# Decoder layer on 8 cores: norms by ln and exp, convolution read from PSUM, weight splits in fixed slots

**Trace summary.** One profiled execution on the slowest core, in us unless ns is written; L12 is line 12 of the kernel. 1 busy time (PEld: TensorE's weight loads), 2 busy tenths in 40 slices (PEclk: granted clock), 3 DMA queues, 4 the chain that ended last, 5 costly groups with the idle time before them and its releaser, 6 DMA issues.

```text
span 223.6 us, 6272 instructions; the slowest of 8 cores (220.7 to 223.6 us)
## 1 busy us (share of the span) xinstructions
PE 210.0 (94%) x2670; PEld 202.6 (91%) x2670; DVE 189.2 (85%) x357; ACT 155.1 (69%) x249; POOL 29.2 (13%) x56
## 2 busy tenths in 40 slices
PE   7699999899999999999999999999999998999980
PEld 7689998899697999999989999999999997999970
DVE  2446899999988998885989999999979899899755
ACT  3301693999799287315299899899968995888540
POOL 1000220000000000000012141615445111000000
PEclk9799999999999999999999999999999999999996
DMA  5999999999999999999999999999999999993002
GB/s 126 288 312 335 361 311 350 344 341 343 343 333 331 373 275 311 341 275 306 315 309 306 311 315 337 327 331 340 334 341 349 327 347 318 337 328 147 0 3 96
DMA packets 11021, 66.07 MB, mean 295 GB/s; under 512 B 1365, under 2 KB 2158, under 8 KB 3568
## 3 DMA queue, kind: packets, MB, share of 16 engines
q1 hardware_dynamic: 10848, 65.65, 89.1%
q10 hardware_dynamic: 144, 0.01, 0.0%
HBM read 64.44 MB, written 1.21 MB: 294 GB/s over the span
## 4 chain that ended last, share of the span: by engine, by line
PE 58%; DVE 18%; DMA 14%; ACT 4%; issue 2%; SPq 1%; DVEq 0%; ACTq 0%
PE PS L799 14%; PE PS L804 13%; PE PS L806 13%; PE PS L805 13%; DMA W<-in_every 8%; DMA Xp<-in_every 7%; DVE Wl L507 5%; DVE cc L743 2%; ACT Pm L364 2%; PE PS L911 2%; PE PS L928 1%; DVE ssum L727 1%; DVE tmp L516 1%; DVE ssum L562 1%; PE PS L897 1%
## 5 line engine op out<-in xcount | busy, mean ns | idle before, releaser
L507 DVE SCALAR_TENSOR_TENSOR Wl<-W,Wh 128x2048 f16<-128x2048 f32 x40 | 91.9, 2305 | 3.6 <-ACT Wh L317 3.6
L317 ACT ACTIVATE Wh<-W 128x2048 f16<-128x2048 f32 x40 | 75.1, 1900 | 6.4 <-DMA W<-in_every 6.4
L799 PE MATMUL PS<-H,W 128*128 128x131 f32 (+1 forms) x608 | 73.4, 280 | 3.9 <-DMA W<-in_every 2.8
L799 PEld LDWEIGHTS PS<-H,W 128*128 128x128 f32 x608 | 71.3, 193 | 4.6 <-DMA W<-in_every 3.1
L804 PE MATMUL PS<-Hh,Wh 128*128 128x131 f16 x336 | 59.8, 223 | 0.4 <-issue 0.4
L806 PE MATMUL PS<-Hh,Wl 128*128 128x131 f16 x336 | 59.8, 221 | 0.0
L805 PE MATMUL PS<-Hl,Wh 128*128 128x131 f16 x336 | 59.8, 220 | 0.0
L489 POOL TENSOR_TENSOR cc<-cc,cq 128x2 f32<-128x2 f32 x24 | 19.9, 829 | 126.1 <-ACT cc L440 126.1
L804 PE MATMUL PS<-Gh,Wh 128*128 128x131 f16 x192 | 34.0, 223 | 1.0 <-DVE Gl L754 0.9
L805 PE MATMUL PS<-Gl,Wh 128*128 128x131 f16 x192 | 33.9, 220 | 0.0
L806 PE MATMUL PS<-Gh,Wl 128*128 128x131 f16 x192 | 33.9, 221 | 0.0
(11 more groups left out here) (195 smaller groups left out, 280.8 us busy)
## 6 DMA issues: line engine op xcount, KB each, us to landing
W<-in_every SPq DMA_DIRECT2D x58, 1024.0 KB, 12.3
W<-in_every SPq DMA_DIRECT2D x2, 512.0 KB, 7.3
gmsb<-in_every SPq DMA_DIRECT2D x1, 774.0 KB, 23.8
X<-in_every SPq DMA_DIRECT2D x2, 262.0 KB, 5.1
out_y<-X SPq DMA_DIRECT2D x2, 262.0 KB
Xp<-in_every SPq DMA_DIRECT2D x1, 512.0 KB, 14.9
attsb<-in_every SPq DMA_DIRECT2D x1, 264.5 KB, 18.4
ropesb<-in_every SPq DMA_DIRECT2D x1, 259.0 KB, 15.0
```

The costliest lines, as they stand in the source:

```text
L317: A(Wh[:, s % NH, :], W[:, c % NW, :], ACT.Copy, scale=W_UP).then_inc(hi_done, 1)
L507: STT(Wl[:, s % NH, :], W[:, SPLIT[s] % NW, :], W_UP, Wh[:, s % NH, :], ALU.mult, ALU.subtract)\
L799: return MM(out, W[:, c % NW, blk(i)], x, start=first, stop=last)
```

**Timings so far.**

| what | value |
|---|---|
| device time, median | 225.27 us |
| device time of the profiled execution | 225.35 us |
| span of its slowest core | 223.6 us |
| TensorE busy | 210.0 us |
| VectorE busy | 189.2 us |
| ScalarE busy | 155.1 us |
| TensorE's waits, all together | about 7 us |
| of these, for the first weights | 2.8 us |
| one whole chunk on TensorE (32 records) | 3.66 us |
| DMA rate, mean over the span | 295 GB/s |

**Reference program.**

```python
h = rms_norm(x, g_mix)
u, vg, q, k, v, ga, gb = in_projection(h, w_in, ...)     # gelu(u), LN(gelu(v)), q, k, v, two gates
q, k = rotary(q, pos), rotary(k, pos)
y_a = u * (tril(w_s) @ vg + b_s)                         # spatial gate in blocks of 128 positions
y_b = softmax(band(q k^T), sink) @ v                     # window of 128, 8 heads, 2 kv heads
x = x + (sigmoid(ga) * (y_a @ w_pa) + sigmoid(gb) * (y_b @ w_pb)) @ w_o
z = rms_norm(x, g_ffn) @ w_up                            # 1024 -> 6144
c = conv_b + sum(conv_w[t] * shift(z, t) for t in 0, 1, 2)
x = x + (gelu(c[:3072]) * c[3072:]) @ w_down
y = rms_norm(x, g_final)
# rms_norm: x * rsqrt(mean(x*x) + 1e-6) * g; all in float32
```

**Modification.**

- Norms: `Ln` and `Exp(-0.5 x)` on ScalarE, one Newton step on VectorE without a reciprocal; sums of squares by pairwise additions in place of one strided reduction. The table sets are loaded by hand.
- 35 chunks are split in place of 40; the number of splits at each point is read from two plans, `HI_PLAN` and `LO_PLAN`.
- In the up projection the taps and the first convolution term read PSUM; the copy to z is left only for the first 2 chunks (before, 3 chunks were normed by VectorE).
- Scores, weighted values and spatial mix: matmuls on half the rows or half the columns of the array, in alternating order.
- The order of attention, gate and projections changes; k and v of the own positions use the normed H.
- The norm's columns come with X in one transfer; the last chunk comes in four transfers and is used whole; 18 warm-up matmuls in place of 10.

```diff
-WARM_UP = 10
+WARM_UP = 18
-UNNORMED = 3
-UP_WHOLE = (0, 1, 2, 5, 8, 10, 14, 17, 19, 21, 23)
-WHOLE = tuple(range(C_U)) + (C_U + 1, C_GB, C_O) + tuple(C_UP + j for j in UP_WHOLE)
+UNNORMED = 2
+UP_WHOLE = (0, 1, 2, 6, 10, 11, 13, 14, 17, 19, 20, 23)
+EARLY = (5, 6, 7, 8, 9)
+WHOLE = tuple(range(C_U)) + EARLY + (C_O,) + tuple(C_UP + j for j in UP_WHOLE) + (CHUNKS - 1,)
 SPLIT = [c for c in range(CHUNKS) if c not in WHOLE]
...
-        sp.dma_start(W[:, 0, 0:CH // 2], w_first[0]).then_inc(w0_in, 16)
-        load_x(1)
+        sp.dma_start(xsb[:, n_cols + 4 * T:n_cols + KT * T], x_own[:, n_cols + 4 * T:n_cols + KT * T])\
+            .then_inc(x_in[1], 16)
+        sp.dma_start(W[:, 0, 0:CH // 2], w_first[0]).then_inc(w0_in, 16)
...
+        for i in range(PIECES):
+            sp.dma_start(W[:, c % NW, n * i:n * i + n], w_last[i]).then_inc(last_in[i], 16)
...
-            A(root[:, c], var[:, c], ACT.Sqrt).then_inc(root_done, 1)
+            A(tmp[:, c], PS[:, bank, c], ACT.Ln, scale=1.0 / D, bias=epsc[:, 0:1]).then_inc(ln_done, 1)
+            act.wait_ge(ln_done, n)
+            A(root[:, c], tmp[:, c], ACT.Exp, scale=-0.5).then_inc(root_done, 1)
...
-            link(V.reciprocal(t, v))
-            dve.wait_ge(steps_sem, steps)
-            link(TT(t, t, s, ALU.mult))
-            link(STT(s, s, -0.5, t, ALU.mult, ALU.mult))
-            return STT(out, s, 1.5, t, ALU.add, ALU.mult)
+            link(TT(t, s, s, ALU.mult))
+            link(STT(t, t, -0.5, v, ALU.mult, ALU.mult))
+            return STT(out, t, 1.5, s, ALU.add, ALU.mult)
...
+                link(TT(acc[:, :, :], sq1[:, 0:2, 0:T], sq1[:, 2:4, 0:T], ALU.add))
...
-                A(z[:, j % NCC, :, :], PH[:, up_bank(j), :, 0:T], ACT.Copy, scale=back(C_UP + j)).then_inc(z_act, 1)
+                A(cnew[:, j, :, 0:5], PH[:, up_bank(j), :, P - 2:T], ACT.Copy, scale=back(C_UP + j)).then_inc(cnew_done, 1)
...
-                last = STT(cc[:, j % NCC, s, n:TP], z[:, j % NCC, s, 0:TP - n], cpar[:, j, s, t:t + 1],
+                last = STT(cc[:, j % NCC, s, n:TP], up_src(j, s, 0, TP - n), up_par(j, s, t),
...
-            for kt in range(2):
-                last = MM(PS[:, g, :], V2[:, kt, :], PT[:, g, kt, :], start=kt == 0, stop=kt == 1)
+        for kt in range(2):
+            for g in range(KVH):
+                last = MM(PS[rows_of[g], g, :], V2[:, kt, HD * g:HD * g + HD], PT[:, g, kt, :],
+                          start=kt == 0, stop=kt == 1)
...
-            MM(PS[:, 3 + a // 2, 256 * (a % 2):256 * (a % 2) + 256], vn[:, blk(a)],
-               ws[:, 2 * a:2 * a + 2, :].rearrange("p h t -> p (h t)"), start=True, stop=True)
+            for e in range(2):
+                MM(PS[rows_of[e], 3, blk(a)], vn[:, HD * (2 * a + e):HD * (2 * a + e) + HD], ws[:, 2 * a + e, :],
+                   start=True, stop=True)
```

More of the change, by code:

```diff
@@ L174, in build @@
     x_in = [sem("x_in0"), sem("x_in1"), sem("x_in2")]
-    cols_in, rope_in, att_in, attE_in = sem("cols_in"), sem("rope_in"), sem("att_in"), sem("attE_in")
+    rope_in, att_in, attE_in = sem("rope_in"), sem("att_in"), sem("attE_in")
+    last_in = [sem(f"last_in{i}") for i in range(PIECES)]
     lnv_in, gm_in, wsE_in, conv_in = sem("lnv_in"), sem("gm_in"), sem("wsE_in"), sem("conv_in")
@@ L225, in build @@
     assert not any(C_UP + j in part for j in range(UNNORMED))
[L227 to L233, removed]
     def back(c):
@@ L240, in up_bank, with bank_free, up_src, up_par @@
         return (4 + j) % 7
-    def z_of(j):
-        return (z_dve, j + 1) if j < UNNORMED else (z_act, j - UNNORMED + 1)
+    def bank_free(j):
+        return (z_dve, j + 1) if j < UNNORMED else (conv_done, j + 1)
+    def up_src(j, s, c0, c1):
+        return z[:, j, s, c0:c1] if j < UNNORMED else half(up_bank(j), s, c0, c1)
+    def up_par(j, s, t):
+        return (cback if j >= UNNORMED and C_UP + j in part else cpar)[:, j, s, t:t + 1]
     block_cm = nc.Block()
@@ L273, in _ @@
         load_w(5)
+        sp.dma_start(attsb[:, :], att_rows).then_inc(att_in, 16)
+        sp.dma_start(attE[:, :], att_ex).then_inc(attE_in, 16)
+        load_w(6)
         sp.dma_start(gmsb[:, :], gm_rows).then_inc(gm_in, 16)
         sp.dma_start(wsE[:, :, :], ws_ex).then_inc(wsE_in, 16)
-        load_w(6)
+        for c in range(7, 9):
+            load_w(c)
         sp.dma_start(convsb[:, :], conv_rows).then_inc(conv_in, 16)
-        for c in range(7, 20):
+        for c in range(9, 20):
             load_w(c)
@@ L293, in _ @@
         sp.dma_start(gm_sample, vnE[EX - 1:EX, :]).then_inc(stored, 16)
-        for c in range(20, CHUNKS):
+        for c in range(20, CHUNKS - 1):
             load_w(c)
+        c = CHUNKS - 1
+        sp.wait_ge(*((lo_done, part[c - NW] + 1) if c - NW in part else (w_used, c - NW + 1)))
+        n = CH // PIECES
+        for i in range(PIECES):
+            sp.dma_start(W[:, c % NW, n * i:n * i + n], w_last[i]).then_inc(last_in[i], 16)
         sp.wait_ge(cnew_done, NPAIR + 1)
@@ L305, in _, with hi @@
         A = nc.scalar.activation
+        LN_EXP, GELU_TANH = "natural_log_exp_and_others", "gelu_apprx_tanh_and_others"
         n_hi = [0]
-        def split_hi(n=1, used=CHUNKS):
-            for _ in range(min(n, room(used) - n_hi[0])):
+        hi_plan = iter(HI_PLAN)
+        def hi():
+            for _ in range(next(hi_plan)):
                 s = n_hi[0]
@@ L350, in _, with take_u @@
              lambda r: PH[r, 0:2, :, 0:T].rearrange("p b h c -> p (b h) c")).then_inc(q_swap, 1)
+        norm_root(2, slice(T, TK), 6)
+        hi()
         act.wait_ge(w_used, C_KV + 1)
         swap(lambda r: Ksw[r, :], lambda r: PS[r, 2, 0:TK]).then_inc(k_swap, 1)
-        split_h(1)
-        split_hi()
+        A(Vt[:, 0:T], PS[:, 3, 0:T], ACT.Copy).then_inc(v_ev, 1)
+        hi()
+        nc.scalar.preload_act_table_set(GELU_TANH)
+        hi()
         act.wait_ge(w_used, C_GV + 2)
         A(gvT[:, :, :], PH[:, 4:6, :, 0:T].rearrange("p b h c -> p (b h) c"), ACT.Gelu_apprx_tanh).then_inc(gv_rdy, 1)
[L361 to L374, removed]
-            act.wait_ge(w_used, C_U + i + 1)
[L376 to L381, removed]
+        hi()
+        nc.scalar.preload_act_table_set(LN_EXP)
+        def take_u(i):
+            act.wait_ge(w_used, C_U + i + 1)
+            A(U[:, 2 * i:2 * i + 2, :], PH[:, 6 + i, :, 0:T], ACT.Copy, scale=back(C_U + i)).then_inc(u_ev, 1)
         def gate(i):
@@ L396, in attended, with softmax @@
             A(YB[r, :, 0:P], PS[r, g, :].rearrange("p (r t) -> p r t", r=GRP), ACT.Copy).then_inc(yb_rdy, 1)
+        take_u(0)
+        hi()
+        act.wait_ge(lnv_done, 1)
+        A(lnr[:, 1, :], lnr[:, 0, :], ACT.Ln).then_inc(ln_done, 1)
+        act.wait_ge(ln_done, 3)
+        A(lnr[:, 1, :], lnr[:, 1, :], ACT.Exp, scale=-0.5).then_inc(lns_done, 1)
+        hi()
+        def softmax(g):
+            act.wait_ge(nm_done, g + 1)
+            for r in range(GRP):
+                last = A(Pm[:, g, r, :], Pm[:, g, r, :], ACT.Exp, scale=SCALE, bias=nm[:, g, r:r + 1],
+                         accum_out=sm[:, g, r:r + 1])
+            last.then_inc(exp_done, 1)
+            act.wait_ge(esin_done, g + 1)
+            A(es[:, g, :], es[:, g, :], ACT.Exp).then_inc(es_done, 1)
+            hi()
+        take_u(1)
+        hi()
+        softmax(0)
+        act.wait_ge(nmr_rdy, 1)
+        for i, (n, bank, v) in enumerate(((P, 0, vn), (EX, 5, vnE))):
+            A(v[:, :], PS[0:n, bank, :], ACT.Identity, scale=lnr[0:n, 2, i:i + 1], bias=lnr[0:n, 3, i:i + 1])\
+                .then_inc(vraw, 1)
+        hi()
+        softmax(1)
+        act.wait_ge(nmE_done, 1)
+        A(Pe[:, :], Pe[:, :], ACT.Exp, scale=SCALE, bias=stE[:, 1:2], accum_out=stE[:, 3:4])
+        A(stE[:, 4:5], stE[:, 2:3], ACT.Exp).then_inc(expE_done, 1)
+        nc.scalar.preload_act_table_set(GELU_TANH)
+        hi()
         for i in range(KT):
             gate(i)
-            if i < KVH:
-                probs(i)
-            if i == 2:
+            if i == 0:
+                act.wait_ge(u_ev, 2)
+                A(U[:, :, :], U[:, :, :], ACT.Gelu_apprx_tanh).then_inc(u_rdy, 1)
+            hi()
+            if 1 <= i <= KVH:
+                probs(i - 1)
+                hi()
+            if i == 3:
                 attended(0)
                 attended(1)
-            if i == 4:
+                hi()
+            if i == 5:
+                act.wait_ge(ya_rdy, 1)
+                A(YAh[:, :, :], YA[:, :, :], ACT.Copy, scale=X_UP).then_inc(y_hi, 1)
+                hi()
+            if i == 6:
                 act.wait_ge(yb_rdy, 2)
@@ L408, in _ @@
                 A(YBh[:, :, :], YB[:, :, :], ACT.Copy, scale=X_UP).then_inc(y_hi, 1)
[L409 to L414, removed]
+                hi()
+        nc.scalar.preload_act_table_set(LN_EXP)
+        hi()
         for i in range(4):
-            split_hi(MERGE_SPLITS[i])
             act.wait_ge(mg_rdy, i + 1)
```

(210 more changed lines are left out.)

298 lines of the change are left out of this document (148 added, 150 removed).

**Predicted.** TensorE, busy 210.0 of 223.6 us, was taken to bound the kernel. The sum was written 225.3 + 4.5 - 4.5 - 2.5 - 0.5 - 0.5 = 221.8, rounded to 221.5 us, range 217.0 to 225.6.

**Outcome.** Change in run time: +9.4%.

| | before | after |
|---|---|---|
| device time, median | 236.01 us (224.76 to 247.22, 4 executions) | 246.81 us (245.73 to 256.93, 4 executions) |
| device time of the profiled execution | 225.35 us | 245.73 us |
| span of its slowest core | 223.6 us | 243.8 us |
| mean granted TensorE clock, by core | 0.984 to 0.992 | 0.866 to 0.872 |
| TensorE, VectorE, ScalarE busy | 210.0, 189.2, 155.1 us | 232.2, 169.1, 139.0 us |

The change made the kernel slower: ratio 1.094, 95% interval 1.084 to 1.104.

A forecast was written before the change was run, and what follows sets the result against it.

The forecast's parts named there:

- The one way to a slow outcome: Half-array pairs do not overlap and TensorE waits a further 2 us: about 228 us; slower by over 2% had chance 0.08.
- Scores, values and mix as half-array pairs: On TensorE, 9.5 us busy together; if the pairs overlap about half goes, some 4.5 us, held for likely.
- Five more whole chunks: On TensorE, a whole chunk takes 3.66 us against 2.78 split; five add 4.4, say 4.5 us.
- Waits after 15 us: TensorE's waits for U, Gl, the sums and MG, some 3 us, of which 2.5 were expected to go.
- The tail: Last matmul to end, 7.4 us: reciprocal of 0.99 leaves, ln and exp of about 0.3 each enter, 0.5 less.
- The start: Before the second weight chunk, which lands only at about 14 us whatever the 18 warm-up matmuls do: 0.5 us counted.
- the last chunk in pieces: The last weight chunk arriving in pieces: another 0.5 us less.

The follow-up runs named there:

- three series of the changed kernel: The changed kernel as first measured, run again without edit, and run once more as control on another chip: 246.81, 245.45 and 245.43 us.
- both changed kernels that were profiled: The changed kernel with no warm-up matmul, and with 10 plus score matmuls in serial order: 242.81 and 242.62 us, ratios 1.008 and 1.005 to the kernel before.

**Why the prediction was wrong.**

**The outcome is the granted clock.** I forecast 221.5 us and 217.0 to 225.6; the kernel took 246.81. The main cause is a stretch of about 160 us in which TensorE is granted 0.81 of its clock, which came to most cores of the changed kernel and to no core in the profiled execution of the kernel before. The cores have or lack it in pairs (0-1, 2-3, 4-5, 6-7). Over three series of the changed kernel, 45 of 56 such pairs had it, with a median span of 243.3 us a core; the cores without it had 221.65 us. The same program thus costs 21.7 us more with it. In the kernel before, in the two of these series that list its cores, 14 of 56 pairs had it, with spans of 244.6 and 222.1 us. And the metric is the slowest of eight cores, so one pair is enough: it hit all 14 executions of the changed kernel and 10 of 14 of the kernel before.

One profiled execution of the changed kernel shows both cases side by side. Core 6 kept the clock, core 0 lost it at about 53 us; the windows 54 to 90, 115 to 172 and 172 to 210 us of each:

```profile
54.00:90.00 36.00, 34.62 (x519) 32.49 (x519) 29.22 (x39) 25.53 (x26) 0.00 (x0) 1.00 1.00 331
...
115.00:172.00 57.00, 57.00 (x735) 56.92 (x733) 51.60 (x128) 41.65 (x109) 11.97 (x23) 1.00 0.99 331
172.00:210.00 38.00, 37.97 (x616) 37.69 (x614) 34.22 (x50) 30.20 (x43) 4.61 (x4) 1.00 0.78 262
```

```profile
54.00:90.00 36.00, 35.46 (x470) 33.31 (x470) 26.30 (x32) 22.31 (x22) 0.00 (x0) 0.81 1.00 329
...
115.00:172.00 57.00, 57.00 (x634) 56.90 (x634) 47.94 (x108) 38.43 (x87) 11.92 (x18) 0.81 0.84 279
172.00:210.00 38.00, 38.00 (x434) 37.92 (x432) 28.23 (x58) 26.39 (x52) 4.00 (x8) 0.81 0.86 282
```

TensorE is busy all the time on both and gets through 735 records on one and 634 on the other.

The failed step is the price of TensorE's work. The sum took 3.66 us for a whole chunk and 0.058 us for a record of a split one, both read at the full clock, for the whole span; it used a lower clock, 0.89, only for the first 15 us, and gave no chance to another level later. The one way to a slow outcome that it named, pairs of small matmuls that do not overlap and a longer wait for splits, 228 us, is not what happened. A whole chunk on a core at 0.81 (core 7 of the execution whose page stands above) and at full clock (core 6 of the one above), from their chains:

```profile
137.79 4.36 PE PS L850 x32
121.85 3.65 PE PS L850 x32
```

Three split chunks in a row took 9.80 us on the first and 8.45 on the second.

**What in the change brings it.** Two places are told apart by where the clock falls. With 18 warm-up matmuls it fell early, at 13 to 20 us, on 5 of the 11 pairs that dropped in three profiled executions, and at 51 to 54 us on the other 6. With 10 or none it fell at 52 to 54 us on all 7 pairs that dropped in three profiles, and never early. (On the chip that gives 0.81 in short stretches, the first of them came at 17 to 20 us without any warm-up matmul, so this holds for the long stretches alone.) The warm-up matmuls alone (18 in place of 10) raised the share of dropped pairs from 9 of 24 to 14 of 16 on one chip. On another it was 15 of 20 with 18 and 8 of 16 with none, and in the kernel before 6 of 16 with 18 against 4 of 28 with 10, with early drops too; these two point the same way and are not clear of chance.

The drop at 52 us comes without the warm-up matmuls too, so it has another cause. That this is the rest of the change is likely but not shown: with 10 or no warm-up matmuls 27 of 56 pairs of the changed kernel dropped against 14 of 56 of the kernel before, yet no execution of the kernel before with its own 10 warm-up matmuls was profiled while it dropped, so nobody has seen where its clock falls. The early float32 alone is not enough: with chunks 0 to 9 whole, the kernel before had the drop on none of 16 pairs. Nor is the overlap of the half-array scores needed: with these in serial order and 10 warm-up matmuls, 10 of 16 pairs dropped. What it is stays open: the weaving of attention and projections changed as a whole between 30 and 52 us, and it was not taken apart further.

**The ratio says more than the medians do.** Where both kernels ran on one chip and every core was listed, the medians over all executions were 245.45 us after against 246.47 before, and 245.43 against 246.65. There the changed kernel was no slower in the median; what it lacked is the undisturbed 225 us, which the kernel before had in 4 of 14 executions and the changed one in none of 9. In the first series two of four executions of the kernel before had it, and none of five of the changed one. On a chip that gives 0.81 in short stretches to the changed kernel, and to the kernel before as low a mean clock, the changed kernel without warm-up took 1.008 of the time of before.

**The sum at full clock.** Even with the clock, 221.5 us was too much gain (its terms add up to 221.8, which was rounded down): the changed kernel with 10 warm-up matmuls, in the one execution without a drop, took 225.05 us, where the kernel before took 224.7 to 226.3. Core 6 had the full clock in a profile of each kernel, and both spans are 221.9 us. Term by term:

- *Scores, values and mix as half-array pairs that overlap, 4.5 us less: right.* They took 3.0, 3.7 and 2.8 us before (core 5) and 2.0, 1.9 and 1.0 after (core 6), 4.6 us less. The groups of core 6 after, and last the scores of a changed kernel in which they alone were put back in serial order:

```profile
L928 PE MATMUL PS<-K,Q 64*128 64x256 f32 x16 | 2.0, 387 | 0.0
L965 PE MATMUL PS<-PT,V 128*64 128x512 f32 x8 | 1.9, 605 | 1.1 <-ACT PT L385 1.1
L974 PE MATMUL PS<-gmsb,vn 128*64 128x128 f32 x16 | 1.0, 273 | 0.0
L928 PE MATMUL PS<-K,Q 64*128 64x256 f32 x16 | 3.0, 387 | 0.0
```

  The same 16 score matmuls of 387 ns each are busy 2.0 us in alternating order and 3.0 in serial order, so neighbours on different rows overlap. The Trainium skill, page "TensorE: Matmul & The Clock Gate", Part 3, says that small matmuls at different tile positions of the array run concurrently; the trace agrees. The mix of the sample's rows, which the sum left out, also fell, from 1.5 to 0.6 us.
- *Five more whole chunks, 4.5 us more: right in size.* The last of them stands in the chain at 3.67 us, against 2.82 for a split one (a third of the 8.45 us above).
- *Waits after 15 us, 2.5 us less: wrong, and the term that failed at full clock.* The wait for U (up to 1.1 us) went, but new ones came. TensorE's waits after 15 us on core 6 of the changed kernel:

```profile
PE PS L965 <- ACT PT L385: 1.1, 1, 1.1
PE PS L855 <- DVE MGl L573: 1.1, 1, 1.1
PE PS L878 <- ACT sq L504: 0.5, 1, 0.5
PE PS L950 <- ACT vnE L414: 0.3, 1, 0.3
PE PS L850 <- DVE MG L755: 0.2, 1, 0.2
```

  These sum to 3.2 us; on the same core before it was 1.7 us (U 1.1, sq 0.4, MG 0.2). Core 6 shows a larger rise than most: the eight cores of the kernel before have 1.4 to 3.4 us of such waits, 2.4 in the mean, and the eight cores that kept the clock in three profiles of the changed kernel (with 18, 10 and no warm-up matmuls) have 2.0 to 3.5, 2.6 in the mean. So nothing was gained where 2.5 us were counted on.
- *The tail, 0.5 us less: right.* It went from 7.5 to 7.0 us. In the chain after, the reciprocal of 0.99 us is gone and Ln is in:

```profile
215.59 0.51 PE PS L878 x2
216.11 0.38 ACT tmp L508
216.59 0.30 DVE var L562
216.93 0.31 DVE tmp L555
```

- *The start and the last chunk in pieces, 0.5 us less each: nothing.* TensorE still got the second weight chunk only at 14.0 us. The last matmul of the weights ended at 214.9 us against 214.4 before.

By stages on core 6: w_o began at 87.5 us against 90.5, 3.0 us ahead. When the last matmul of the up projection started, at 179.7 us against 180.3, 0.6 was left: a further whole chunk of 0.9 us and the new wait for MGl of 1.1 took most of it. The last whole chunk of the down projection, 0.9 us, took the rest.

**What to carry to other kernels.**

In a kernel that keeps TensorE of all eight cores busy, the granted clock is part of the outcome of a change: read it by core and by stretch over many executions of both kernels, and compare cores at the same clock before reading a gain or a loss out of the schedule. Warm-up matmuls beyond what the start needs bought nothing here (the second weight chunk came as late as before) and went with more drops. Work saved on one engine turns up as waits elsewhere: sum the waits of the limiting engine, on all cores, at the places where the new order joins two engines before counting old waits as gained.

**What the runs showed of the hardware that was not expected.**

- A granted clock of 0.81 for about 160 us at a time, while TensorE stayed busy, in five traces that also have pairs without it; one pair's stretch ended only at 182 us after a start at about 5. The limiter of the Trainium skill's page ("TensorE: Matmul & The Clock Gate", Part 1) is told for a whole die and for as long as the load lasts. Here the cores went in pairs, with 222 us on one pair and 243 us on another of the same die, and the clock came back under the same load. In the profiled execution of the kernel before, all eight cores had TensorE busy nearly throughout (94% on the slowest) at mean clocks of 0.984 to 0.992. The execution of the changed kernel that took 256.93 us, which was not profiled, is another case: all four cores of one die had a mean clock of 0.810 to 0.818, which fits nearly the whole span at that level.
- Chips differ. Two had these long stretches; on a third, both changed kernels that were profiled had stretches at 0.81 of some 3 to 40 us again and again. There the mean clock was about 0.89 and the medians were 240.8 to 242.8 us for all three kernels, the kernel before included.
- A clock of 0.81 costs less than its ratio. By the ratio, work would take 1.23 times as long, and 160 us at 0.81 would cost 30 us; the cores ended 21.7 us later. In the up projection a whole chunk took 1.19 times as long (4.36 us against 3.65), three split ones 1.16 times (9.80 against 8.45), and 735 records against 634 in 57 us is 1.16 too. What in a matmul does not slow down with the clock was not looked for.
